# Reading a matmul's moving columns from the two halves of a row in turn

## The diff under test

`in_turn` turns a row of n tokens into the order 0, n/2, 1, n/2+1, and so on; the chunk products read their moving operand in it. Token a of half s so lands in column 2a+s of the bank. `bank` gives a bank back in the order of the tokens, as two runs with a step of two, and every reader of the banks takes it with `halves` of its other operands. What lies in SBUF stays in the order of the tokens, and the products of the attentions (in `aux`) stay as they were.

```diff
+        def in_turn(ap):
+            return ap.rearrange("p (s a) -> p a s", s=2)
+
+        def halves(ap):
+            return ap.rearrange("p (s a) -> p s a", s=2)
+
+        def bank(ob, n, rows=slice(0, P)):
+            return acc[rows, ob, 0:n].rearrange("p (a s) -> p s a", s=2)
...
-                    act.activation(ybh[:, 4 * g + ob, :], acc[:, ob, 0:SEQ], ACT.Copy, scale=vec[:, k:k + 1])\
+                    act.activation(halves(ybh[:, 4 * g + ob, :]), bank(ob, SEQ), ACT.Copy, scale=vec[:, k:k + 1])\
...
-            def times_rms(at, chunks, dst, cols, scale=None, rows=P):
+            def times_rms(at, chunks, dst, cols, scale=None):
...
-                    dve.tensor_tensor(dst(ob), acc[0:rows, ob, 0:n], scale[0:rows, cols], ALU.mult)\
+                    dve.tensor_tensor(halves(dst(ob)), bank(ob, n), halves(scale[:, cols]), ALU.mult)\
...
             def x1(t):
-                return lambda kt: t[:, kt, :]
+                return lambda kt: in_turn(t[:, kt, :])
 
             def x2(t):
-                return lambda kt: t[:, kt, 0:SEQ]
+                return lambda kt: in_turn(t[:, kt, 0:SEQ])
...
             def ffn(start, c0, c1, n, x0):
                 def turn(at, first):
-                    xs = (lambda kt: xh[:, kt, c0:c0 + n], lambda kt: xl[:, kt, c0:c0 + n], n)
+                    xs = (lambda kt: in_turn(xh[:, kt, c0:c0 + n]), lambda kt: in_turn(xl[:, kt, c0:c0 + n]), n)
```

More of the change, by code:

```diff
@@ L581, in _ @@
                     act.wait_ge(chunk_used, CD)
-                act.activation(quad_a[:, ob, Q0:L], acc[:, ob, 0:NQ], ACT.Copy).then_inc(bank_free, 1)
+                act.activation(halves(quad_a[:, ob, Q0:L]), bank(ob, NQ), ACT.Copy).then_inc(bank_free, 1)
             high_part(AT_CKV, 0)
@@ L863, in residual @@
                     wait_block(at, chunks, ob)
-                    src = acc[:, ob, 0:n]
+                    src = bank(ob, n)
                     if scale is not None:
-                        dve.tensor_tensor(quad_a[:, ob, 0:n], src, scale[:, 0:n], ALU.mult)
+                        dve.tensor_tensor(halves(quad_a[:, ob, 0:n]), src, halves(scale[:, 0:n]), ALU.mult)
                         dve.drain()
-                        src = quad_a[:, ob, 0:n]
-                    hb = flat(h[:, bass.ds(b0 + ob, 1), cols])
+                        src = halves(quad_a[:, ob, 0:n])
+                    hb = halves(flat(h[:, bass.ds(b0 + ob, 1), cols]))
                     dve.tensor_tensor(hb, src, hb, ALU.add).then_inc(bank_free, 1)
@@ L1030, in _ @@
                 wait_block(AT_CKV, CD, k)
-                dve.tensor_tensor(quad_a[:, k, :], acc[:, k, 0:L], rstd[:], ALU.mult).then_inc(bank_free, 1)
+                dve.tensor_tensor(halves(quad_a[:, k, :]), bank(k, L), halves(rstd[:]), ALU.mult).then_inc(bank_free, 1)
             wait_block(AT_CKV, CD, 3)
-            dve.tensor_tensor(kpe, acc[0:ROPE, 2, 0:L], rstd[0:ROPE, :], ALU.mult).then_inc(bank_free, 2)
+            dve.tensor_tensor(halves(kpe), bank(2, L, slice(0, ROPE)), halves(rstd[0:ROPE, :]), ALU.mult).then_inc(bank_free, 2)
             low_parts(AT_QUP, 2)
@@ L1057, in _ @@
                     wait_block(at, 2, ob)
-                    dve.tensor_tensor(qrope[:, 2 * ob, Q0:L], acc[0:ROPE, ob, 0:NQ], rs_a[0:ROPE, Q0:L], ALU.mult)
-                    dve.tensor_tensor(qrope[:, 2 * ob + 1, Q0:L], acc[ROPE:P, ob, 0:NQ], rs_a[ROPE:P, Q0:L], ALU.mult)\
-                        .then_inc(bank_free, 1)
+                    for half, rows in enumerate((slice(0, ROPE), slice(ROPE, P))):
+                        last = dve.tensor_tensor(halves(qrope[:, 2 * ob + half, Q0:L]), bank(ob, NQ, rows),
+                                                 halves(rs_a[rows, Q0:L]), ALU.mult)
+                    last.then_inc(bank_free, 1)
             for g in range(4):
@@ L1155, in _ @@
                     wait_block(at, CH, ob)
-                    dve.tensor_tensor(oq[:, ob, :], acc[:, ob, 0:NQ], rs_b[:, 0:NQ], ALU.mult).then_inc(bank_free, 1)
+                    dve.tensor_tensor(halves(oq[:, ob, :]), bank(ob, NQ), halves(rs_b[:, 0:NQ]), ALU.mult).then_inc(bank_free, 1)
             outputs(NA, HEADS - 1, mixah, mixal, VEC["out_g"])
@@ L1206, in turn @@
                         wait_block(at, CD, ob)
-                        dve.tensor_tensor(quad_a[:, ob, 0:SEQ], acc[:, ob, 0:SEQ], quad_b[:, ob, 0:SEQ], ALU.mult)\
+                        dve.tensor_tensor(halves(quad_a[:, ob, 0:SEQ]), bank(ob, SEQ), halves(quad_b[:, ob, 0:SEQ]),
+                                          ALU.mult)\
                             .then_inc(bank_free, 1)
@@ L1254, in branch @@
                     wait_block(at, CH, ob)
-                    dve.tensor_tensor(dst(ob), acc[:, ob, 0:SEQ], quad_a[:, ob, 0:SEQ], ALU.mult).then_inc(bank_free, 1)
+                    dve.tensor_tensor(halves(dst(ob)), bank(ob, SEQ), halves(quad_a[:, ob, 0:SEQ]), ALU.mult).then_inc(bank_free, 1)
             def masked_exponentials(hd):
@@ L1303, in _ @@
                     k = VEC["pool_scale"] + 4 * g + ob
-                    dve.scalar_tensor_tensor(ybl[:, 4 * g + ob, :], acc[:, ob, 0:SEQ], vec[:, k:k + 1],
-                                             ybh[:, 4 * g + ob, :].bitcast(F32), ALU.mult, ALU.subtract)\
+                    dve.scalar_tensor_tensor(halves(ybl[:, 4 * g + ob, :]), bank(ob, SEQ), vec[:, k:k + 1],
+                                             halves(ybh[:, 4 * g + ob, :].bitcast(F32)), ALU.mult, ALU.subtract)\
                         .then_inc(bank_free, 1)
@@ L1420, in x1 @@
             def x1(t):
-                return lambda kt: t[:, kt, :]
+                return lambda kt: in_turn(t[:, kt, :])
             def x2(t):
-                return lambda kt: t[:, kt, 0:SEQ]
+                return lambda kt: in_turn(t[:, kt, 0:SEQ])
             def xq(t):
-                return lambda kt: t[:, kt, 0:NQ]
+                return lambda kt: in_turn(t[:, kt, 0:NQ])
             def xtail(t):
-                return lambda kt: t[:, kt, Q0:L]
+                return lambda kt: in_turn(t[:, kt, Q0:L])
             def first_chunk(x_hi, x_lo, n):
@@ L1473, in _ @@
             for g in range(4):
-                group(AT_KVUP.past(g, g), 1, lambda kt: lath[:, CQB + kt, :], lambda kt: latl[:, CQB + kt, :], L)
+                group(AT_KVUP.past(g, g), 1, lambda kt: in_turn(lath[:, CQB + kt, :]),
+                      lambda kt: in_turn(latl[:, CQB + kt, :]), L)
             pe.wait_ge(dist_landed, 48)
@@ L1575, in turn @@
                 def turn(at, first):
-                    xs = (lambda kt: xh[:, kt, c0:c0 + n], lambda kt: xl[:, kt, c0:c0 + n], n)
+                    xs = (lambda kt: in_turn(xh[:, kt, c0:c0 + n]), lambda kt: in_turn(xl[:, kt, c0:c0 + n]), n)
                     norm_in_first_group(at, *xs, x0) if first else group(at, CD, *xs)
-                    group(shifted(at, CD, 1), CD, lambda kt: xh[:, kt, c1:c1 + SEQ], lambda kt: xl[:, kt, c1:c1 + SEQ],
-                          SEQ)
+                    group(shifted(at, CD, 1), CD, lambda kt: in_turn(xh[:, kt, c1:c1 + SEQ]),
+                          lambda kt: in_turn(xl[:, kt, c1:c1 + SEQ]), SEQ)
                 turn(start, True)
@@ L1660, in _ @@
                         hi, lo = whi[:, slot, c:c + P], wlo[:, slot, c:c + P]
-                        pe.matmul(acc[:, ob, 0:SEQ], hi, ph[:, b, :], start=t == 0, stop=False)
-                        pe.matmul(acc[:, ob, 0:SEQ], hi, pl[:, b, :], start=False, stop=False)
-                        last = pe.matmul(acc[:, ob, 0:SEQ], lo, ph[:, b, :], start=False, stop=t == 1)
+                        pe.matmul(acc[:, ob, 0:SEQ], hi, in_turn(ph[:, b, :]), start=t == 0, stop=False)
+                        pe.matmul(acc[:, ob, 0:SEQ], hi, in_turn(pl[:, b, :]), start=False, stop=False)
+                        last = pe.matmul(acc[:, ob, 0:SEQ], lo, in_turn(ph[:, b, :]), start=False, stop=t == 1)
                     if ob < 3:
```

## The program it belongs to

```python
def first_block(x, ...):
    h = concatenate([meta, x], axis=1)
    proj = rmsnorm(h, mix_norm_g[l]) @ w_in[l]
    ...   # neighbourhood attention and latent attention, 8 heads each
    h = h + mix @ w_out[l]
    h = h + conv_glu(rmsnorm(h, ffn_norm_g[l]), w_gate[l], w_up[l], conv_w[l], conv_b[l], w_down[l])
    return h[:, N_META:]

def second_block(x, ...):
    h = h + hybrid_mixer(rms_norm(h, norm_mix[l]), w_in[l], w_pool[l], ..., w_out[l], rel_bias)
    h = h + swiglu(rms_norm(h, norm_ffn[l]), w_gate[l], w_up[l], w_down[l])
    return rms_norm(h, norm_final)
```

## Baseline

| | before |
|---|---|
| time, median of 3 runs | 2774.17 us (2774.03 to 2775.17) |
| span of the profiled execution | 2772.8 us |
| TensorE busy | 2758.5 us, 99% |
| VectorE busy | 1660.6 us, 60% |
| ScalarE busy | 1252.6 us, 45% |
| matmuls | 22866 |
| HBM read | 493.31 MB, 179 GB/s over the span |

### Its profile

One profiled execution on the slowest core, in us unless ns is written; L12 is line 12 of the kernel. 1 busy time (PEld: TensorE's weight loads), 2 busy tenths in 40 slices (PEclk: granted clock), 3 DMA queues, 4 the chain that ended last, 5 costly groups with the idle time before them and its releaser, 6 DMA issues.

```text
span 2772.8 us, 58075 instructions
## 1 busy us (share of the span) xinstructions
PE 2758.5 (99%) x22866; PEld 2733.4 (99%) x22866; DVE 1660.6 (60%) x2223; ACT 1252.6 (45%) x1563; POOL 85.9 (3%) x123
## 2 busy tenths in 40 slices
PE   9999999999999999999999999999999999999998
PEld 9999999999999999999999999999999999999998
DVE  7767786666666554554556765555655555554444
ACT  6556654443343444433445554444543444443443
POOL 0000000000000000000111400000000000000000
PEclk9999999999999999999999999999999999999999
DMA  7433455555555555555554455555555555555555
GB/s 252 143 133 124 132 188 174 192 180 190 181 187 183 177 195 185 183 189 182 178 184 163 156 181 186 184 187 185 186 187 183 182 182 182 182 189 195 185 183 175
DMA packets 138876, 497.83 MB, mean 180 GB/s; under 512 B 16544, under 2 KB 17056, under 8 KB 138752
## 3 DMA queue, kind: packets, MB, share of 16 engines
q1 hardware_dynamic: 135728, 491.34, 52.4%
q0 software_dynamic: 3024, 4.66, 0.9%
HBM read 493.31 MB, written 2.62 MB: 179 GB/s over the span
## 4 chain that ended last, share of the span: by engine, by line
PE 98%; DVE 1%; ACT 0%; DMA 0%; issue 0%; DVEq 0%; SPq 0%; ACTq 0%
PE acc L1358 31%; PE acc L1360 31%; PE acc L1359 31%; PE aux L1411 1%; PE aux L1391 0%; DVE wlo L829 0%; PE aux L1488 0%; PE aux L1402 0%; PE aux L1491 0%; PE aux L1497 0%; PE aux L1482 0%; PE aux L1417 0%; ACT whi L468 0%; PE aux L1504 0%; PE aux L1604 0%
## 5 line engine op out<-in xcount | busy, mean ns | idle before, releaser
L829 DVE TENSOR_TENSOR wlo<-raw,whi 128x1024 fp32r<-128x1024 f32 x926 | 1121.0, 1227 | 797.8 <-ACT whi L468 794.8
L1358 PE MATMUL acc<-xh,whi 128*128 128x256 f32 (+3 forms) x4968 | 1410.7, 284 | 2.3 <-DVE wlo L829 1.5
L1360 PE MATMUL acc<-xh,wlo 128*128 128x256 f32 (+3 forms) x4968 | 1399.3, 282 | 0.0
L1359 PE MATMUL acc<-xl,whi 128*128 128x256 f32 (+3 forms) x4968 | 1396.3, 281 | 0.0
L468 ACT ACTIVATE whi<-raw 128x1024 fp32r<-128x1024 f32 x926 | 959.1, 1054 | 892.1 <-PE acc L1360 883.6
L1358 PEld LDWEIGHTS acc<-xh,whi 128*128 128x128 f32 (+1 forms) x4968 | 937.3, 189 | 7.9 <-issue 4.9
L1359 PEld LDWEIGHTS acc<-xl,whi 128*128 128x128 f32 (+1 forms) x4968 | 934.8, 188 | 0.4
L1360 PEld LDWEIGHTS acc<-xh,wlo 128*128 128x128 f32 (+1 forms) x4968 | 934.8, 188 | 0.0
L1360 PE MATMUL acc<-acth,wlo 128*128 128x256 f32 x1408 | 395.6, 281 | 0.0
L1358 PE MATMUL acc<-acth,whi 128*128 128x256 f32 x1408 | 395.6, 281 | 0.0
L1359 PE MATMUL acc<-actl,whi 128*128 128x256 f32 x1408 | 395.6, 281 | 0.0
(11 more groups left out here) (304 smaller groups left out, 2281.8 us busy)
## 6 DMA issues: line engine op xcount, KB each, us to landing
raw<-in_wts SPq DMA_DIRECT2D x928, 512.0 KB, 4.2
bias<-distances POOLq DMA_DIRECT2D x64, 32.0 KB, 3.5
bias<-in_na_bias POOLq DMA_DIRECT2D x8, 217.7 KB, 3.4
h<-in_hT SPq DMA_DIRECT2D x3, 544.0 KB, 4.6
out_T<-result SPq DMA_DIRECT2D x3, 384.0 KB, 2.8
h<-in_hT SPq DMA_DIRECT2D x2, 272.0 KB, 4.2
distances<-quads POOLq DMA_DIRECT2D x1, 512.0 KB, 12.5
out_T<-result SPq DMA_DIRECT2D x1, 512.0 KB, 2.7
```

The costliest lines, as they stand in the source:

```text
L829: dve.tensor_tensor(wlo[:, slot_of(at, j), :], raw[:, slot_of(at, j), :], whi[:, slot_of(at, j), :].bitcast(F32), ALU.subtract).then_inc(l ...
L1358: pe.matmul(dst, hi, x_hi(kt), start=kt == 0, stop=False)
L1359: pe.matmul(dst, hi, x_lo(kt), start=False, stop=False)
L1360: last = pe.matmul(dst, lo, x_hi(kt), start=False, stop=kt == chunks * per_chunk - 1)
```

## Forecast, written ahead of the run

TensorE, busy 99% of the span, was taken to set the end. Of 12.2 ns on each of 22,000 products, about 265 us, some 70%, 190 us, would return: likeliest 2580 us, range 2510 to 2800.

## Timing with the edit

The edit saved 5.1% of the run time.

| | before | after |
|---|---|---|
| time, median of 4 runs | 2774.1 us (2773.88 to 2775.17) | 2633.28 us (2632.17 to 2633.74) |
| span of the profiled execution | 2772.8 us | 2632.1 us |

The ratio is 0.9493 (95% interval 0.9479 to 0.9506): the kernel became 141 us, 5.1%, faster.

A forecast was written before the change was run, and what follows sets the result against it.

The forecast's parts named there:

- TensorE's pace from one product to the next: In the feed-forward stretch, 3,364 products took 118.9 ns each; the change was forecast to act on this time.
- The 93% of the chain: The three products of a chunk fill about 93% of the chain that ended last, some 2,590 us.
- the reading of the moving columns: On TensorE, one candidate for the 12.2 ns of each product; its order is all that changes there.
- the 12.2 ns over 106.7: Feed-forward product of 118.9 ns against 256 columns at 2.4 GHz, 106.7 ns; the excess is 10% of each product.
- the share that comes back: Over 22,000 TensorE products, some 70% of about 265 us was taken to come back, 190 us.
- no added wait: On TensorE, the change was said to add and remove no product, weight load or wait.
- The readers: Bank reads on VectorE and ScalarE: 424 ns may grow by a half without reaching the path; next product about 2 us later.
- The strongest way to the other side: TensorE's reads pay ScalarE's 0.89 ns a column: some 230 ns more per product, about 7,700 us; with milder forms, chance 0.36.

## Review

### Why the prediction was right, and 50 us too far

The main cause is shown. A matmul whose moving operand is a straight fp32r row takes more than one clock for each column, at a granted clock of 1.00, and reading the columns in turn from two places takes that loss away. With 512 columns a straight product took 233.3 ns, 0.456 ns a column, and one in turn 216.1 ns, where 512 columns at 2.4 GHz are 213.3. With 256 columns and half the weights a straight one took 116.4 ns, 0.455 ns a column, so the loss grows with the columns. With the products in turn and the readers of the banks left straight, the kernel took 2632.48 us, the same as the full change with 2633.28, against 2774.15 before.

- The forecast that the change acts on TensorE's pace from one product to the next held: 118.9 ns became 111.6 ns in the first feed-forward stretch. 22,000 products by 7.3 ns are 160 us; the busy time fell by 150, since the pace of before was a little under 118.9 ns in other stretches (118.3 ns in the last 2,112 products). The 93% of the chain are nearer 2,580 us than the 2,590 of the forecast, which changes nothing.
- The forecast named the reading of the moving columns as a candidate for the 12.2 ns over 106.7. That was only argued then, and holds for the greater part. The 12.2 itself is a little large: it sets 256 columns against a stretch in which half of the products move 258; by the trace these took 120.1 ns and those of 256 columns 117.5, which leaves 11.7 on average. It is not contention with the other engines: with loads and conversions of the weights cut to a sixteenth, the straight kernel took 2773.93 us and 118.9 ns for a product.
- The term that was mis-sized is the share that comes back: 70% of 265 us, 190 us, was forecast, and 141 us, 53%, came. Nothing in the rows gave the 70%, and the range, 2510 to 2800 us, ran from the whole 265 us back to none, so that the time fell into it says little. What stops the gain is a floor under each product with a weight tile of 128x128: products of 128 columns took 111.4 ns in either order, though their columns need only 53.3. With tiles of 128x64 such products followed each other after 59.4 ns where nothing was waited for, and products of 256 columns in turn after 109.2 instead of 111.6. The load of a half tile took 136 ns where that of a whole one took 188: 52 ns less, as much as the floor fell. So the floor is put down to the load of the weights, which TensorE makes anew for every product (22,866 loads, 22,866 products); that the half tiles also write half of the outputs was not tested apart. Of the 12.2 ns only about 7 could come back by the order of reads.
- The Trainium skill, "TensorE: Matmul & The Clock Gate", LDWEIGHTS, puts a load at the number of weight columns divided by 1.2, in ns, whatever the number of rows: an estimate from it is 107 ns for 128 columns and 53 ns for 64. The floors of 111.4 ns and at most 59.4 ns agree in kind, some 5 ns above it.
- Another 9 us were given back as idle time of TensorE, 6.8 us of it in the first 400 us, where TensorE now waits more often for VectorE (10.1 us idle against 3.3; the longest single wait is 1.6 us, for a bank read, and 0.8 us went to the conversion of a weight chunk). The forecast had counted on no added wait.
- The readers were expected to grow by up to a half without harm. They did not grow: 425 ns against 424 for VectorE's read with a step of two.
- The strongest way to the other side, that TensorE pays for each column read in turn what ScalarE pays (705 against 477 ns), did not happen for two places in turn. (Its sum, some 7,700 us, is a little low: 22,000 products by 228 ns more are about 7,800 us.) The step of it that fails is the transfer from one engine to another. It was no empty worry: with other orders of the same columns TensorE took 166 ns (runs of two in turn), 142 ns (four quarters) and 230 ns (a step of two).

What stays open is what in TensorE's read path favours pairs. Of the orders tried, only two columns in turn from places 16 bytes or more apart reach the floor; 8 bytes apart take 118.2 ns, like straight. No model here explains all of them.

### What to carry to other kernels

Where TensorE is busy throughout, divide a stretch by its count of products and compare that with the columns at the granted clock: here the excess that grew with the columns lay in the moving reads, and the one that did not went with the weight load. A straight fp32r row of 512 columns cost 9% over the clock and an order in turn from two places 1%, at no cost to readers with a step of two. Other types were not run, and the two places have to be chosen by measurement: 8 bytes apart gained nothing. Before counting on the whole excess, time a product with half the columns: with tiles of 128x128 it showed the floor of the weight load, 111.4 ns here, which hides the last part of the gain at 256 columns.

### What was not expected of the hardware

- The order of the moving columns alone moved a product of 256 columns between 111.6 ns (pairs 16, 32, 64 or 512 bytes apart) and 233 ns (a step of four). A step of two columns, two reads to each piece of 16 bytes, took 230 ns, and halves in turn in runs of two 166 ns.
- The Trainium skill, "Advanced Engine Details and Errata", Memory Cachelines, says that each access to another line than the last costs time, and that it takes at least two hits on a line to absorb the latency. By the steps of four and eight (233 and 220 ns) the traces agree; by the halves in turn (111.7 ns, each read on another line) and the step of two (230 ns, two reads to a line) they do not, and the measurements decide.
- In turn, the products of 512 columns took 216.1 ns. The same skill, "TensorE: Matmul & The Clock Gate", Wait — 56ns, not 53.3ns?, gives the columns at 2.4 GHz and about 2.5 ns, 215.7 ns for 512; the traces agree in turn, and disagree by 18 ns for the straight fp32r row.
